# First mixer of a four-layer model: modulation scales first, the first key chunk as a plain fp32 product of scaled tokens, the gate moved to the second chunk

**Profile.** How to read it: one execution, slowest core, us unless ns; L and a number is a source line. 1 busy time by engine, 2 the same in 40 slices (tenths; PEclk the granted TensorE clock), 3 DMA queues, 4 the chain that set the end, 5 groups by cost and what they waited for, 6 DMA issues and landing times.

```text
span 1204.5 us, 19086 instructions
## 1 busy us (share of the span) xinstructions
PE 1158.5 (96%) x7472; PEld 1005.1 (83%) x7476; DVE 741.7 (62%) x1048; ACT 556.6 (46%) x760; POOL 113.6 (9%) x109
## 2 busy tenths in 40 slices
PE   5899998899999989999999999999999999999997
PEld 2587775699999988648999999999999988999996
DVE  2887335697554586745465456776667776654653
ACT  3753232634333453644343346666666655433432
POOL 1000051187100070000000000000000000000000
PEclk9999999899999999999999999999999999999999
DMA  9674464977755540708554635555555434745500
GB/s 352 222 268 165 137 241 105 323 226 241 213 181 179 172 99 1 279 2 282 207 185 168 222 105 144 137 141 156 157 157 157 147 130 161 271 170 205 190 19 36
DMA packets 200241, 209.42 MB, mean 174 GB/s; under 512 B 6027, under 2 KB 167190, under 8 KB 199990
## 3 DMA queue, kind: packets, MB, share of 16 engines
q1 hardware_dynamic: 196480, 197.41, 51.3%
q0 software_dynamic: 2928, 9.02, 2.7%
q10 hardware_dynamic: 774, 2.17, 0.5%
HBM read 207.53 MB, written 2.01 MB: 174 GB/s over the span
## 4 chain that ended last, share of the span: by engine, by line
PE 90%; DVE 4%; ACT 2%; DMA 2%; issue 1%; ACTq 0%; DVEq 0%; SPq 0%
PE bank L2108 23%; PE bank L2110 23%; PE bank L2109 23%; PE bank L2378 2%; PE bank L1932 2%; PE bank L1934 2%; PE bank L1933 2%; PE bank L2505 1%; PE bank L2490 1%; PE bank L2481 1%; PE bank L2515 1%; DMA weight_pool<-in_gla_w_in_dram 1%; PE bank L1863 1%; DMA normed<-in_ctx_dram 1%; DMA weight_pool<-in_mod_w_dram 1%; PE bank L2361 1%
## 5 line engine op out<-in xcount | busy, mean ns | idle before, releaser
L2108 PE MATMUL bank<-hT_high,mlp_up_high 128*128 128x256 f32 x512 | 145.2, 284 | 0.9 <-DVE hT_low L1511 0.9
L2110 PE MATMUL bank<-hT_high,mlp_up_low 128*128 128x256 f32 x512 | 144.9, 283 | 0.0
L2109 PE MATMUL bank<-hT_low,mlp_up_high 128*128 128x256 f32 x512 | 144.9, 283 | 0.0
L2108 PE MATMUL bank<-od_w_high,hT_high 128*128 128x384 f32 x376 | 130.1, 346 | 0.0
L2110 PE MATMUL bank<-od_w_high,hT_low 128*128 128x384 f32 x376 | 126.1, 335 | 0.0
L2109 PE MATMUL bank<-od_w_low,hT_high 128*128 128x384 f32 x376 | 125.8, 334 | 0.0
L1167 DVE TENSOR_TENSOR mlp_down_low<-weight_pool,mlp_down_high 128x2048 fp32r<-128x2048 f32 x32 | 73.3, 2290 | 59.2 <-ACT mlp_down_high L690 59.2
L1167 DVE TENSOR_TENSOR od_w_low<-weight_pool,od_w_high 128x3072 fp32r<-128x3072 f32 x24 | 80.5, 3356 | 40.9 <-ACT od_w_high L690 40.9
L2108 PEld LDWEIGHTS bank<-hT_high,mlp_up_high 128*128 128x128 f32 x512 | 98.1, 192 | 2.8 <-issue 1.9
L2108 PE MATMUL bank<-hT_high,ffn_up_high 128*128 128x256 f32 x352 | 99.9, 284 | 0.0
L2108 PE MATMUL bank<-mlp_down_high,hidden_high 128*128 128x512 f32 x256 | 99.9, 390 | 0.0
(11 more groups left out here) (367 smaller groups left out, 2697.7 us busy)
## 6 DMA issues: line engine op xcount, KB each, us to landing
weight_pool<-in_mlp_w_dram SPq DMA_DIRECT2D x64, 1024.0 KB, 7.8
weight_pool<-in_od_w_in_dram SPq DMA_DIRECT2D x72, 512.0 KB, 5.2
weight_pool<-in_ffn_w_in_dram SPq DMA_DIRECT2D x44, 512.0 KB, 5.7
weight_pool<-in_mod_w_dram SPq DMA_DIRECT2D x20, 1024.0 KB, 8.1
weight_pool<-in_gla_w_in_dram SPq DMA_DIRECT2D x12, 1024.0 KB, 8.3
weight_pool<-in_ffn_w_out_dram SPq DMA_DIRECT2D x22, 512.0 KB, 7.0
weight_pool<-in_gla_w_out_dram SPq DMA_DIRECT2D x2, 2048.0 KB, 14.2
normed<-in_mod_w_dram POOLq DMA_DIRECT2D x16, 256.0 KB, 5.1
```

Source lines behind the costliest of these rows:

```text
L2108: mm(out_, left[0], right[0], start=start, stop=False, **flag)
L2109: mm(out_, left[0], right[1], start=False, stop=False, **flag)
L2110: return mm(out_, left[1], right[0], start=False, stop=stop, **flag)
```

**Old kernel.**

| what | before |
|---|---|
| median of 3 runs | 1206.23 us (1205.76 to 1207.28) |
| profiled execution: its time, its span | 1206.26 us, 1204.5 us |
| TensorE busy, share of the span | 96% |
| VectorE busy, share of the span | 62% |
| 60 to 110 us of the span, VectorE | see the rows below |
| first key chunk on TensorE | from 39.70 us |
| second key chunk on TensorE | from 55.41 us |
| first query chunk (modulation slice 4 done ahead of it) | from 68.37 us |
| first value chunk (slice 5 done ahead of it) | from 82.57 us |
| VectorE busy from 80 to 100 us | 9.71 and 9.93 us of each 10 us |

**Computes.**

```python
silu_c, silu_cc = silu(c), silu(c_ctx)
mod_l = (silu_c @ mod_w + mod_b).reshape(1, 6, 1, 1024)      # 6144 columns: 12 slices of 512
mod_c = (silu_cc @ mod_w + mod_b).reshape(6, 1, 1024)
h_lat = rms_norm(lat, norm_g[0]) * (1.0 + mod_l[:, 1]) + mod_l[:, 0]   # shift: slices 0, 1; scale: slices 2, 3
h_ctx = rms_norm(ctx, norm_g[0]) * (1.0 + mod_c[1]) + mod_c[0]
...
z = h @ w_in                       # q 512, k 512, v 1024, r 1024, glr 32 columns
g = log_sigmoid(einsum('blzr,zrk->blzk', glr, w_gate) + b_gate) / 16   # then cumulative sums in chunks of 64
```

**Modification.** The order of the first slices becomes 2, 3 (scale), then 0, 1 (shift). As soon as the scales are there, the tokens are scaled without their shift, and the first key chunk is multiplied with them as a plain fp32 product without any splitting. Slices 0 and 1 are worked off in the midst of that chunk. The part of the shift is a separate small product (`shift_rows`), turned and added to the two key tiles when VectorE copies them out. The gate columns and gate products move behind and into the second key chunk. A square-root table load is put ahead on ScalarE. The later slices 4 to 7 come two chunks later (`LATE_AFTER`), and the lists of ScalarE and VectorE are put in a new order.

```diff
-GLA_USED = [("proj_ps", 2), ("proj_ps", 4), ("proj_ps", 6), ("proj_ps", 8), ("half_used", 1), ("proj_ps", 12), ("half_used", 2),
+GLA_USED = [("glr_ps", 1), ("proj_ps", 4), ("proj_ps", 6), ("proj_ps", 8), ("half_used", 1), ("proj_ps", 12), ("half_used", 2),
             ("proj_ps", 16), ("half_used", 3), ("proj_ps", 18), ("half_used", 4), ("proj_ps", 20)]
-LATE_AFTER = {1: (4,), 3: (5,), 5: (6,), 7: (7,)}
+FIRST_SLICES = (2, 3, 0, 1)
+LATE_AFTER = {3: (4,), 5: (5,), 7: (6,), 9: (7,)}
...
-        for i in range(4):
-            ring_slice(i)
-        for c in range(len(GLA_CHUNKS)):
+        ring_slice(2)
+        ring_slice(3)
+        ring_weights(0)
+        for half in range(2):
+            L["mod", 0, half] = plan(f"mod0_{half}", 10240 + SLOT * half, [(0, (4, 512), mod_v[:, 4 * half:4 * half + 4, 0, :])],
+                                     ("mod_rows", slice_count(0)), ring=f"w_mlp{2 + half}")
+        ring_slice(1)
+        ring_weights(1)
+        for c in range(2, len(GLA_CHUNKS)):
...
-            first = L[GLA_CHUNKS[0]]
-            g.wait_ge(first.sem, first.value)
-            g.wait_ge(s["hT_dve"], 6)
-            for half in range(2):
-                at = SLOT // 2 * half
-                g.tensor_copy(gla_high[0][:, at:at + SLOT // 2], pool[:, first.at + at:first.at + at + SLOT // 2]).then_inc(s["gla_hi_first"], 1)
...
+            def tokens_scaled(k, n):
+
+                cols = slice(256 * n, 256 * n + 256)
+                src = bank[k // 2][:, 256 * (k % 2):256 * (k % 2) + 256] if n else turned[:, k, cols]
+                return act.activation(scaled[:, k, cols], src, ACT.Copy, scale=eff[:, n, k:k + 1])
...
+            mod_copy(2)
             norm_stats(1, res, s["x_loaded"], 16)
             tokens_out(0)
-            mod_copy(1)
+            mod_copy(3)
+            act.wait_ge(s["hT_act"], 2)
+            act.wait_ge(s["eff_ready"], 2)
+            for k in (0, 1):
+                tokens_scaled(k, 0)
+            for k in (0, 1):
+                act.wait_ge(s["xT_ps"], 4 + k // 2 + 1)
+                tokens_scaled(k, 1).then_inc(s["hT_act"], 1)
+            act.wait_ge(s["eff_ready"], 4)
+            for k in (4, 5):
+                act.wait_ge(s["xT_ps"], 4 + k // 2 + 1)
+                tokens_scaled(k, 0)
+                tokens_scaled(k, 1).then_inc(s["hT_act"], 1)
...
+            mod_copy(0)
+            act.wait_ge(s["mod_cols"], 3)
+            act.wait_ge(s["hT_act"], 8)
+            act.wait_ge(s["hT_dve"], 8)
+            tokens_shifted((0, 2))
+            mod_copy(1)
+            tokens_high(0)
             gla_split_high(1)
+            act.wait_ge(s["mod_cols"], 4)
+            tokens_shifted((4, 6))
+            tokens_high(1)
+            gla_split_high(2)
...
             gate_inputs(0)
+            gla_split_high(3)
             gate_exp(0)
             gate_inputs(1)
-            gla_split_high(2)
+            gla_split_high(4)
             gate_exp(1)
             for z in range(2):
                 act.activation(G2[:, z], G2[:, z], ACT.Ln, bias=1.0).then_inc(s["gate_ln"], 1)
@@ -764,22 +798,20 @@
                 act.wait_ge(s["d_ready"], 2 * z + 2)
                 act.activation(G1[:, z], G1[:, z], ACT.Exp, scale=1.0 / GATE_NORM).then_inc(s["exp_d"], 1)
 
-            gla_split_high(3)
             mod_copy(4)
-            gla_split_high(4)
+            gla_split_high(5)
             gate_exponents(0)
             gate_to_end(0)
-            gla_split_high(5)
+            gla_split_high(6)
             mod_copy(5)
             gate_exponents(1)
             gate_to_end(1)
-            gla_split_high(6)
             gla_split_high(7)
+            gla_split_high(8)
             mod_copy(6)
-            gla_split_high(8)
             gla_split_high(9)
+            gla_split_high(10)
             mod_copy(7)
-            gla_split_high(10)
             gla_split_high(11)
...
+            def scale_half(half):
+
+                dve.wait_ge(s["mod_cols"], half + 1)
+                eff_scale(0, 1, 1, 0, 4 * half, 4)
+                eff_scale(1, 1, 0, 0, 4 * half, 4)
+                dve.wait_ge(s["eff_ready"], 2 * half + 2)
+
+            def tokens_scaled(k, n):
+
+                cols = slice(256 * n, 256 * n + 256)
+                if n:
+                    dve.wait_ge(s["xT_ps"], 4 + k // 2 + 1)
+                src = bank[k // 2][:, 256 * (k % 2):256 * (k % 2) + 256] if n else turned[:, k, cols]
+                return dve.tensor_scalar(scaled[:, k, cols], src, eff[:, n, k:k + 1], None, ALU.mult)
...
+            norm_scale(0, xn, xn)
+            norm_scale(1, res, rG, tiles=(0,))
+            tokens_out(0)
+            mod_reduce(2)
+            norm_scale(1, res, rG, tiles=(1,))
+            scale_half(0)
+            dve.wait_ge(s["hT_dve"], 2)
+            for k in (2, 3):
+                tokens_scaled(k, 0)
+            mod_reduce(3)
+            scale_half(1)
+            for k in (2, 3):
+                tokens_scaled(k, 1).then_inc(s["hT_dve"], 1)
+            for k in (6, 7):
+                tokens_scaled(k, 0)
+                tokens_scaled(k, 1).then_inc(s["hT_dve"], 1)
+            tokens_out(1)
+            chain(dve.memset(reset, 1.0))
+            chain(dve.memset(reset[:, ::2 * SEQ], 0.0))
+            chain(dve.memset(reset[:, 0:2048].rearrange("p (h c i) -> p h c i", c=8, i=CHUNK)[:, :, 4:8, 0], 0.0))
+            mod_reduce(0)
+            dve.wait_ge(s["mod_cols"], 3)
+            dve.wait_ge(s["hT_act"], 8)
+            dve.wait_ge(s["hT_dve"], 8)
+            tokens_shifted((1, 3))
+            mod_reduce(1)
+            dve.wait_ge(s["mod_cols"], 4)
+            dve.tensor_copy(silc[:, :, 2:4], mods[:, 0:KD, :]).then_inc(s["vec_cols"], 1)
+            tokens_shifted((5, 7))
+            tokens_low(0)
             dve.wait_ge(s["glr_ps"], 1)
+            dve.tensor_copy(shift_rows, bank[2][:, 0:256]).then_inc(s["glr_ready"], 1)
+            dve.wait_ge(s["glr_ps"], 2)
             dve.tensor_copy(glr_parts, bank[0][:, :]).then_inc(s["glr_ready"], 1)
...
-                if j < 4:
+                if j < 2:
+                    for n in range(2):
+                        cols = slice(256 * n, 256 * n + 256)
+                        ins = dve.tensor_scalar(kT[:, j, cols], b[:, cols], key_shift[:, j, 1 - n:2 - n], None, ALU.add)
+                elif j < 4:
...
-            gla_split_low(0)
-            gate_abs(0)
-            dve.wait_ge(s["xT_ps"], 8)
-            chain(dve.memset(reset, 1.0))
-            chain(dve.memset(reset[:, ::2 * SEQ], 0.0))
-            chain(dve.memset(reset[:, 0:2048].rearrange("p (h c i) -> p h c i", c=8, i=CHUNK)[:, :, 4:8, 0], 0.0))
             gla_split_low(1)
-            gate_abs(1)
+            dve.wait_ge(s["glr_ps"], 3)
+            shifts = bank[3][:, 0:256].rearrange("p (c g q) -> p c q g", c=2, g=4)[:, :, 2:4, :]
+            chain(dve.tensor_reduce(key_shift, shifts, AX, ALU.add))
+            tokens_low(1)
+            dve.wait_ge(s["glr_ps"], 4)
+            dve.tensor_copy(glrT, bank[1][:, :]).then_inc(s["glr_ready"], 1)
             proj(0)
             proj(1)
             gla_split_low(2)
+            gate_abs(0)
+            proj(2)
+            proj(3)
+            gla_split_low(3)
+            gate_abs(1)
+            proj(4)
+            proj(5)
+            gla_split_low(4)
             gate_logs(0)
-            proj(2)
             gate_scan(0)
             gate_ends(0)
-            proj(3)
-            gla_split_low(3)
-            gate_to_ends(0)
-            proj(4)
-            proj(5)
-            mod_reduce(4)
-            gla_split_low(4)
-            gate_logs(1)
             proj(6)
             proj(7)
+            mod_reduce(4)
+            gla_split_low(5)
+            gate_to_ends(0)
+            gate_logs(1)
             gate_scan(1)
             gate_ends(1)
-            gla_split_low(5)
+            gla_split_low(6)
             gate_to_ends(1)
-            mod_reduce(5)
             decayed(0)
             decayed_to_end(0)
-            gla_split_low(6)
-            decayed(1)
             for j in range(8, 12):
                 proj(j)
+            gla_split_low(7)
+            mod_reduce(5)
+            decayed(1)
             decayed_to_end(1)
-            gla_split_low(7)
-            mod_reduce(6)
             gla_split_low(8)
             for j in range(12, 16):
                 proj(j)
             gla_split_low(9)
-            mod_reduce(7)
+            mod_reduce(6)
             gla_split_low(10)
             gla_split_low(11)
+            mod_reduce(7)
...
-            mod_slice(0)
+            mod_slice(2)
+            pe.wait_ge(s["pool_zeroed"], 2)
+            for _ in range(6):
+                mm(bank[1][:, :], zero[:, 0:P], zero[:, :], start=True, stop=True)
             turn_tokens(0, xn)
-            mod_slice(1)
-            mod_turn(0)
-            mod_slice(2)
-            mod_turn(1)
-            turn_tokens(1, rG)
+            mod_turn(2)
```

(186 more changed lines are left out.)

**After the run.** New time over old: 1.0105, so slower.

The changed kernel takes 1218.80 us (median of 4 runs, 1218.44 to 1220.91) against 1206.06 us of the kernel before (1205.76 to 1207.28): ratio 1.0105, 95% interval 1.0093 to 1.0118. It is slower by 12.7 us. In the profiled executions the stage after the weight chunks (the attention's first products, counted by the semaphore `sT_ps`) starts at 167.31 us instead of 154.56: 12.75 us later. So the whole loss is made before that point.

A forecast was written before the change was run, and what follows sets the result against it. TensorE was taken to bound what follows the value chunks, with VectorE nearly full. A third value chunk 5.9 us later plus 2.4 us for a slice and its turn gave +8 us, passed to the end: 1214 us, range 1205 to 1219.

The forecast's parts named there:

- first key chunk with the slices in between: First key chunk on TensorE, plain fp32: starts near 25 us, 14 us for sixteen products, 19 with the slices.
- first query chunk: TensorE's first query chunk: starts at about 61.5 us, against 68.37 before with one slice (1.85 us) already done.
- head start: Gain at the first query chunk from starting the key chunk earlier: 5 us ahead of the kernel before.
- gate row copied: Copy of the gate's small row, in the second key chunk: only at about 54 us, against 42.69 before.
- first logs: First logs of the gate: near 75 us, after the logarithm's table load near 72 (59.53 before).
- wait for the bank of the third tile: First value chunk: VectorE does logs (3.5 us) and scan (4.4) before freeing the bank; TensorE stands about 3 us.
- VectorE stands at the reduction of slice 4: Reduction sits ahead of the next chunk's low split, its turn comes behind the current chunk: VectorE idles 6 us.
- wait ahead of the second value chunk: TensorE stands 3 us more, because the low split it needs is queued behind the reduction of slice 4.
- first value copy: VectorE's first copy of value tiles: at about 113 us, after two scans and logs, splits and decays; 104.97 before.
- The third value chunk: Starts on TensorE with the first value copy at about 113 us instead of 107.01: +5.9 us.
- a slice and its turn still to do: At the third value chunk, 2.4 us of TensorE work remains that was already done there before.
- The rival: Gate chain earlier than reckoned or VectorE's order leaves TensorE fed; 5 us of the start survive: 1201 us; faster 0.17.

**Why the prediction was right.**

**The main cause.** The changed kernel is 12.7 us slower (1218.80 against 1206.06 us) because of the order of VectorE's list. The gate work now comes 11 to 13 us later, and in this order short copies that free TensorE's output banks stand behind long gate work, and a short reduction whose input is late stands ahead of a weight split that could run. TensorE waits for them: 3.57 us inside the first value chunk, 2.69 ahead of the second, 5.41 ahead of the third, with a low clock behind each. With nothing but VectorE's list reordered, no instruction more or less, the kernel took 1201.87 us against 1206.85 of the kernel before (ratio 0.9959, 0.9945 to 0.9973). So the new start is worth about the 5 us that were forecast for it (3.3 to 6.6 by the interval), and the order cost 17.7, the low clock behind the waits included.

**Direction and mechanism: right.** The prediction was 1214 us, range 1205 to 1219, with 0.72 for slower. The measured 1218.80 lies only 0.2 us inside the range, and that is luck: the forecast had no term for the slower clock of TensorE behind its waits (below). It went along the lists of the engines with the durations of the trace before, and its dates came out close:

| step of the forecast | forecast us | trace of the change us |
|---|---|---|
| first key chunk with the slices in between (25.19 to 44.07) | 19 | 18.9 |
| first query chunk | 61.5 | 61.43 |
| head start | 5 | 5.0 |
| gate row copied | 54 | 53.67 |
| first logs | 75 | 75.65 |
| wait for the bank of the third tile | 3 | 3.57 |
| VectorE stands at the reduction of slice 4 | 6 | 7.55 |
| wait ahead of the second value chunk | 3 | 2.69 |
| first value copy | 113 | 113.99 |

**The bank of the third tile of the first value chunk.** The forecast said that the logs and the scan of the gate stand ahead of VectorE's copy that frees it. With only the two query copies put ahead of them the kernel took 1213.66 us, +6.8 to before instead of +12.7.

**The reduction of modulation slice 4.** The forecast said that VectorE has it ahead of the low split for the very next chunk, while the turn on TensorE that it needs comes behind the current one. With only the reduction moved two splits back the kernel took 1210.39 us, +3.8. Moved by one place only, it took 1217.66 us; in that kernel VectorE still stood 3.74 us for the turn. The Trainium skill, "PSUM — Partial Sum Buffer", section "Engine vs sequencer instructions", says that the queues of ScalarE, VectorE and GpSimd are strictly first in, first out. The trace agrees: the split behind the reduction had its input at 79.72 us and ran at 92.42; with the reduction moved behind it, it ran at 84.61, right behind the copies.

**The third value chunk.** The forecast said that two scans and logs, the splits and the decays hold the first value copy back, and with it the bank that this chunk needs. With only the four value copies moved ahead of the second direction's exponents and decays, the kernel took 1211.81 us, +5.2. The three single moves bring 5.9, 8.9 and 7.5 us against the +12.7 of the change, 22.3 in sum, where all together brought 17.7: parts of the waits are the same delay handed on, so they don't add up. The first of the three, for example, makes the second and the third wait come 5.2 us earlier and leaves their lengths as they were.

**The size: too small by 4.7 us.** The forecast summed +5.9 for the later third value chunk and +2.4 for a slice and its turn still to do, and took 8. Measured, the third value chunk came 7.9 us later (114.82 against 106.94 in TensorE's timeline), and behind it 4.9 us more were lost (12.75 in all at the next stage), of which 2.4 are that slice and turn. The missing term is TensorE's clock: the forecast counted each wait at its length and every chunk at the full clock. Behind the waits the granted clock was 0.76 (over 84.3 to 91.5 us), 0.59 (94.8 to 99.0) and 0.51 (114.8 to 119.0) of 2.4 GHz, so partly or wholly its 1.2 GHz level; the first value chunk's last two tiles took 7.20 us instead of 5.59 and the third value chunk 12.90 instead of 11.06. That is 1.6 + 1.8 = 3.4 us. With TensorE kept busy by products of zeros in the waits the clock stayed at 1.00, and the kernel was at +9.3 to before instead of +12.7: again 3.4 us (2.6 between the two medians themselves). In that kernel VectorE also stood 5.96 us at the reduction where 6 were forecast, against 7.55 in the change: that date was off by the clock as well. What the low clock took in the second value chunk (12.73 instead of 11.10 us) cost nothing, as TensorE waited for VectorE right behind it. The rest is about 1 us. With the clock kept up, the third value chunk still started 6.4 us later than before (113.32 against 106.94), where 5.9 were counted: the forecast let it start together with VectorE's first value copy, and in the traces of the change and of this kernel it starts 0.8 and 0.7 us behind the start of that copy. Behind it 3.0 us were lost where 2.4 were counted, 0.34 of them in one more wait for a low split. The Trainium skill, "TensorE: Matmul & The Clock Gate", Part 1, says that an idle TensorE falls to half its clock and gets it back only once it has been busy; the granted clocks just named agree. Not every stand did it, though: with only the reduction moved two splits back, the clock behind a wait of 2.29 us stayed at 1.00.

**The rival.** Named as the strongest way to a faster kernel was that VectorE's order leaves TensorE fed and the 5 us of the start survive, at 1201 us. The change did not have that order; with that order the kernel took 1201.87 us. The same run excludes that the late gate chain is by itself too much for VectorE.

**Left open.** How VectorE's old order would have done with the late gate, and whether putting the gate products back ahead of the second key chunk would give more, was not tried.

**What to carry to other kernels.**

When a change makes one chain start later, go through the in-order list of each engine that carries it and ask of every short instruction what it waits for and who waits behind it: a reduction of 0.2 us ahead of its input cost about 9 us here. Put the copies that free the bottleneck's buffers, and the splits that feed it, ahead of long work that nobody needs yet; do that before judging the change. Count for each wait of TensorE not only its length but also the slower products behind it, unless another wait follows that swallows them.

**What was not expected of the hardware.**

The waits of 3.57, 2.69 and 5.41 us were each followed by a stretch of low clock that cost 1.6, 1.6 and 1.8 us, while the chunk behind a wait of 2.29 us (the run with the reduction far behind) took 10.97 us at a granted clock of 1.00, the full pace. With products of zeros in bf16 in the three waits, 0.22 us apart, the clock stayed at 1.00, although 0.53, 0.74 and 1.01 us of the waits stayed idle behind them. And the start is not the same in every execution: in one profiled run the context tokens came 1.4 us later, TensorE then stood 1.72 us, its clock was 0.71 from 21 to 25 us, and the first query chunk came 2.1 us later (63.56 against 61.43). A stand of 1.79 us at the same place, in the kernel with all three places reordered, was not followed by a low clock (1.00 from 21 to 25 us), so no run here shows what decided between the two.
